# Compressed pages turned by VectorE in 32 by 32 squares: values early in an iteration, the next sample's keys at its end

### What is the reference?

```python
# per sample n (the same function also runs once on the prompt's own 512 rows):
rows = cache_kv_cmp[page_table[n]].reshape(2048, 2, 4, 64)    # token, key/value, head, dim
# blocks of 32 tokens, a new one every 16 tokens: 127 blocks; for c = key, value:
hid = silu(block.reshape(32 * 64) @ cmp_w1[c] + cmp_b1[c])     # 2048 -> 128
out = hid @ cmp_w2[c]                                          # 128 -> 64; keys are then normed and turned by rope
# the queries score the 127 compressed keys; the scores choose 64-token blocks of the past;
# attention over compressed, chosen and window rows is added with gates
```

### What does the change do?

The rows of a sample are gathered in four transfers, so that the partitions hold groups of 4 tokens; VectorE turns them by 32 by 32 transposes straight from `stage` to `xt`, 4 instructions of 128 by 1024 elements for keys and 4 for values. TensorE's turns, ScalarE's and VectorE's copies of them, and GpSimd's copies to `pieces` go. Keys and values have an `xt` each. VectorE turns the values of sample n+1 early in iteration n (two instructions after the compressed keys are done, two after the maximum of the window scores), and the keys of sample n+2 at its end. The order of the rows on the partitions changes with it, so `cmp_w1` is loaded in 16 transfers in place of 2, and a second table of indices (`quarters`) is loaded from the page table in 16 transfers beside the 8 that were there. The prompt's own rows are turned in the same way by 2 instructions. The diff, cut to its core:

```diff
+def load_w1(sp, I, w1, c, loaded):
+    src = I["cmp_w1"][c].rearrange("(s a q) (b d) e -> s a d (q b) e", s=2, a=4, b=2)
+    for s in range(2):
+        for a in range(4):
+            sp.dma_start(w1[32 * a:32 * a + 32, c, 8 * s:8 * s + 8, :], src[s, a]).then_inc(loaded, 16)
+
+def turn_blocks(dve, tile, xt, c, M, t):
+    src = tile.rearrange("p (q x) -> p q x", q=4)[:, :, c * BKV * BD:(c + 1) * BKV * BD]
+    out = flat(xt, "pqhbm").rearrange("p (j m) -> p j m", m=M)[:, :, 32 * t:32 * t + 32]
+    return dve.transpose(out, src)
+
+def compress_products(pe, w1, xt, c, k, out, M):
+    for o in range(2):
+        last = pe.matmul(out, w1[:, c, o * 8 + k, :], xt[:, k // 2, :, k % 2, o:o + M - 1],
+                         start=(k == 0 and o == 0), stop=(k == 7 and o == 1))
+    return last
+
+def load_quarters(pool, I, blk, t, name, out, loaded):
+    src = I[name].rearrange("g (r q) c h d -> (g r) (q c h d)", q=4)
+    pool.indirect_dma_start(out, None, src, bass.IndirectOffsetOnAxis(ap=blk[:, t:t + 1], axis=0)).then_inc(loaded, 16)
 # projection, SyncE: the prompt's rows come back in 4 transfers of 8 KB rows, not 8 with 256 B pieces
 # prompt, SyncE
-                sp.dma_start(S.w1[:, c], I["cmp_w1"][c].rearrange("(k q) d e -> (q d) k e", q=2)).then_inc(E["w_in"], 16)
+                load_w1(sp, I, S.w1, c, E[f"w_in{c}"])
...
+            four = I["page_table"].rearrange("n (t j) -> j n t", j=4)
+            for a in range(4):
+                for j in range(4):
+                    at = 32 * a + 8 * j
+                    sp.dma_start(S.quarters[at:at + 8, :, :], four[j].partition_broadcast(8),
+                                 allow_slow_non_contiguous=True).then_inc(E["page_in"], 16)
 # prompt, GpSimd
-            pool.wait_ge(E["page_in"], 16 * (PAGE // CST))
+            pool.wait_ge(E["page_in"], 16 * (PAGE // CST + 16))
...
-            pool.wait_ge(E["xt_tr"], 16)
-            load_blocks(pool, I, S.blk, "cache_kv_cmp", S.stage[:, :], E["rows_in"])
+            pool.wait_ge(E["xt_ok"], 2)
+            for t in range(4):
+                load_quarters(pool, I, S.blk, t, "cache_kv_cmp", S.stage[:, t * QUARTER:(t + 1) * QUARTER], E["rows_in"])
 # prompt, VectorE
-            compress_dve(dve, E, 0, M, xt, kcv, ss, tmp, S.kg0, C, bank)
+            for c in range(2):
+                turn_blocks(dve, S.stage[:, 0:QUARTER], xt[:, c], c, M, 0).then_inc(E["xt_ok"], 1)
...
 # sample, GpSimd: copy_pieces is gone
             def next_rows(m):
-                pool.tensor_copy(S.blk[:, :], S.blocks[:, bass.ds(m, 1)])
+                pool.tensor_copy(S.blk[:, :], S.quarters[:, bass.ds(m, 1), :].rearrange("p o t -> p (o t)"))
                 pool.drain()
-                load_blocks(pool, I, S.blk, "cache_kv_cmp", S.stage[:, :], E["rows_in"])
+                hold(pool, E["xt_ok"], m * 2, E["pass_pool"])
+                for t in range(4):
+                    load_quarters(pool, I, S.blk, t, "cache_kv_cmp", S.stage[:, t * QUARTER:(t + 1) * QUARTER], E["rows_in"])
 # sample, TensorE
                 fill_in(0, [6, 7])
-                if with_next:
-                    turn_pieces(seg, n + 1, 1)
...
-            turn_pieces(first[0], 0, 0)
-            products(first[0], 0, range(8))
-            turn_pieces(first[0], 0, 1)
-            products(first[0], 1, range(8))
+            products(0, 0, range(8))
+            products(0, 1, range(8))
             with pe.Fori(0, NS - 1) as n:
-                turn_pieces(both(n), n + 1, 0)
-                attend(both(n), n, True)
+                attend(n, True)
 # sample, VectorE
+            def blocks_out(m, c, ts):
+                if ts[0] == 0:
+                    dve.wait_ge(E["hid_mm"], m * 2 - 1 + c)
+                    if c == 0:
+                        dve.wait_ge(E["rows_in"], m * 64)
+                for t in ts:
+                    last = turn_blocks(dve, S.stage[:, t * QUARTER:(t + 1) * QUARTER], xt[c], c, M, t)
+                if ts[-1] == 3:
+                    last.then_inc(E["xt_ok"], 1)
...
                 dve.drain().then_inc(E["kc_done"], 1)
+                if next_c1:
+                    blocks_out(n + 1, 1, (0, 1))
...
                 dve.tensor_reduce(stat[:, 0:1], s[:, 0:SEL_AT], AX.X, ALU.max, negate=True).then_inc(E["max_ok"], 1)
+                if next_c1:
+                    blocks_out(n + 1, 1, (2, 3))
...
-                if with_next:
-                    pieces_out(seg, n + 1, 1)
...
+                if next_c0:
+                    blocks_out(n + 2, 0, (0, 1, 2, 3))
...
-            pieces_out(first[0], 0, 0)
-            pieces_out(first[0], 0, 1)
-            with dve.Fori(0, NS - 1) as n:
-                pieces_out(both(n), n + 1, 0)
-                attend(both(n), n, True)
-            attend(last, NS - 1, False)
+            for c in range(2):
+                for t in range(4):
+                    last = turn_blocks(dve, S.stage[:, t * QUARTER:(t + 1) * QUARTER], xt[c], c, M, t)
+                last.then_inc(E["xt_ok"], 1)
+            blocks_out(1, 0, (0, 1, 2, 3))
+            with dve.Fori(0, NS - 2) as n:
+                attend(n, True, True)
+            attend(NS - 2, True, False)
+            attend(NS - 1, False, False)
```

More of the change, by code:

```diff
@@ L43 @@
 NSEL = PAST // SELB + 1
+QUARTER = 4 * 2 * BKV * BD
 BIG = 1e30
@@ L1281, in _ @@
             sp.wait_ge(E["outs"], 16 * (3 + 2 + NS))
[L1282 to L1285, removed]
+            src = I["o_cmp_p"].rearrange("o (m a q) c h d -> a m (o q c h d)", a=4, q=4)
+            for a in range(4):
+                sp.dma_start(S.stage[32 * a:32 * a + 32, 0:QUARTER], src[a]).then_inc(E["rows_in"], 16)
             sp.wait_ge(E["g_ok"], 5)
@@ L1549, in _ @@
                 dve.drain().then_inc(E["q_done"], 1)
[L1552 to L1588, removed]
@@ L1591, in compress_act @@
[L1591 to L1609, removed]
@@ L1612, in compress_dve @@
[L1612 to L1635, removed]
@@ new lines, in compress_products @@
+def compress_products(pe, w1, xt, c, k, out, M):
+    for o in range(2):
+        last = pe.matmul(out, w1[:, c, o * 8 + k, :], xt[:, k // 2, :, k % 2, o:o + M - 1], start=(k == 0 and o == 0),
+                         stop=(k == 7 and o == 1))
+    return last
+def load_quarters(pool, I, blk, t, name, out, loaded):
+    src = I[name].rearrange("g (r q) c h d -> (g r) (q c h d)", q=4)
+    pool.indirect_dma_start(out, None, src, bass.IndirectOffsetOnAxis(ap=blk[:, t:t + 1], axis=0)).then_inc(loaded, 16)
@@ L1755, in _ @@
             pe.transpose(bank[:, 5, 0:2], b1r[:, :], ident[0:2, 0:2]).then_inc(E["b1_tr"], 1)
-            compress_pe(pe, E, 0, M, lambda c, h: rows[:, c * BKV + h, :], xt, hid, S.w1, S.w2, kcv, bank, ident, 80)
+            n = BKV * (M - 1)
+            for c in range(2):
+                pe.wait_ge(E["xt_ok"], c + 1)
+                pe.wait_ge(E[f"w_in{c}"], 128)
+                for k in range(8):
+                    last = compress_products(pe, S.w1, xt[:, c], c, k, bank[:, 3 + 3 * c, 0:n].rearrange("p (h m) -> p h m", h=BKV), M)
+                last.then_inc(E["hid_mm"], 1)
+            pe.wait_ge(E["norm_in"], 48)
+            for c in range(2):
+                pe.wait_ge(E["hid_ok"], c + 1)
+                for h in range(BKV):
+                    at = (c * BKV + h) * BD
+                    last = pe.matmul(bank[0:M - 1, 4, at:at + BD], hid[:, c, h, :], S.w2[:, c, :], start=True, stop=True)
+            last.then_inc(E["out_mm"], 1)
             def turn_compressed():
@@ L1844, in _ @@
             act.drain()
-            compress_act(act, E, 0, M, xt, hid, S.b1, ss, bank, C("eps"))
+            for c in range(2):
+                act.wait_ge(E["hid_mm"], c + 1)
+                act.activation(hid[:, c, :, :], bank[:, 3 + 3 * c, 0:BKV * (M - 1)].rearrange("p (h m) -> p h m", h=BKV), ACT.Silu,
+                               bias=S.b1[:, c:c + 1]).then_inc(E["hid_ok"], 1)
+            act.wait_ge(E["kc_sum"], 1)
+            act.activation(ss[0:M - 1, 0:BKV], ss[0:M - 1, 0:BKV], ACT.Sqrt, scale=1.0 / BD, bias=C("eps")[0:M - 1, 0:1]).then_inc(
+                E["kc_root"], 1)
             def exps(u):
@@ L1889, in _ @@
         def _(dve):
-            compress_dve(dve, E, 0, M, xt, kcv, ss, tmp, S.kg0, C, bank)
+            for c in range(2):
+                turn_blocks(dve, S.stage[:, 0:QUARTER], xt[:, c], c, M, 0).then_inc(E["xt_ok"], 1)
+            dve.wait_ge(E["out_mm"], 1)
+            dve.tensor_copy(kcv[0:M - 1, :], bank[0:M - 1, 4, :])
+            dve.drain()
+            x = kcv[0:M - 1, 0:BKV * BD].rearrange("p (a h d) -> p a h d", a=1, h=BKV)
+            dve.wait_ge(E["norm_in"], 48)
+            norm_rope(dve, x, BKV, tmp, ss, S.kg0[0:M - 1, :], C("cos_c")[0:M - 1].unsqueeze(1),
+                      C("sin_c")[0:M - 1].unsqueeze(1), E["kc_sum"], E["kc_root"], 1)
+            dve.drain().then_inc(E["kc_done"], 1)
             dve.wait_ge(E["vcr_zero"], 1)
@@ L1978, in _, with turned_at, out_a_at, out_d_at @@
```

(134 more changed lines are left out.)

148 lines of the change are left out of this document (63 added, 85 removed).

### What did one profiled run look like?

The page is one execution under the profiler, slowest core; times in us unless marked ns, Lnnn a source line. Parts: engine busy times, 40 slices in busy tenths (PEclk is TensorE's granted clock), DMA queues, the critical chain, the costliest instruction groups (busy, mean ns, idle before and its releaser), DMA issues. The chain is left out here.

```text
span 2060.1 us, 25283 instructions
## 1 busy us (share of the span) xinstructions
PE 1909.1 (93%) x9695; PEld 1154.1 (56%) x9695; DVE 711.7 (35%) x1620; ACT 468.1 (23%) x1028; POOL 227.3 (11%) x333
## 2 busy tenths in 40 slices
PE   5779999999999999988989999689889999999878
PEld 3345646554655566447854448556555555555467
DVE  3113323423232422240121313167743444444332
ACT  1301211211121112110020011346542333333310
POOL 0000110010001001100000000034342121111000
PEclk9869999999999999999999999779899999999979
DMA  9941561345136324624211245500024444442431
GB/s 307 387 153 52 211 229 43 141 167 184 72 115 221 126 84 149 240 105 178 80 43 41 82 95 220 184 3 2 1 103 164 184 183 183 183 181 104 147 80 44
DMA packets 119390, 281.72 MB, mean 137 GB/s; under 512 B 33323, under 2 KB 41969, under 8 KB 115546
## 3 DMA queue, kind: packets, MB, share of 16 engines
q1 hardware_dynamic: 101100, 170.57, 24.8%
q0 software_dynamic: 12928, 109.54, 13.2%
q10 hardware_dynamic: 5268, 0.36, 0.2%
HBM read 227.79 MB, written 60.86 MB: 140 GB/s over the span
## 5 line engine op out<-in xcount | busy, mean ns | idle before, releaser
L2187 PE MATMUL sample_bank<-area 128*128 128x508 f32 x512 | 234.3, 600 | 4.8 <-DVE area L2428 4.8
L1080 DVE SCALAR_TENSOR_TENSOR mlstm_cring<-mlstm_cring,mlstm_cur_old,mlstm_bank 128x512 f32<-128x512 f32 x128 | 87.1, 743 | 223.4 <-PE mlstm_bank L842 223.4
L2187 PEld LDWEIGHTS sample_bank<-area 128*128 128x128 f32 x512 | 92.0, 190 | 106.6 <-issue 98.7
L1368 PE MATMUL proj_bank<-stage,area 128*128 128x512 f32 x320 | 142.6, 604 | 6.3 <-ACT area L1445 6.3
L760 PE MATMUL mlstm_bank<-h,stage 128*128 128x272 f32 x512 | 120.7, 398 | 4.1 <-SPq L648 4.1
L815 PE MATMUL mlstm_bank<-h,stage 128*128 128x272 f32 x512 | 121.2, 395 | 0.0
L826 PE MATMUL mlstm_bank<-stage,h 128*128 128x512 f32 x256 | 114.1, 599 | 0.0
L760 PEld LDWEIGHTS mlstm_bank<-h,stage 128*128 128x128 f32 x512 | 98.5, 193 | 25.3 <-SPq L648 4.2
L815 PEld LDWEIGHTS mlstm_bank<-h,stage 128*128 128x128 f32 x512 | 96.0, 190 | 27.9 <-issue 9.1
L777 PE MATMUL mlstm_bank<-stage,h 128*128 128x512 f32 x256 | 110.9, 594 | 0.0
L1368 PEld LDWEIGHTS proj_bank<-stage,area 128*128 128x128 f32 x320 | 60.9, 193 | 87.6 <-issue 86.1
(11 more groups left out here) (512 smaller groups left out, 2707.4 us busy)
## 6 DMA issues: line engine op xcount, KB each, us to landing
stage<-in_a_w_in SPq DMA_DIRECT2D x16, 2048.0 KB, 9.7
mlstm_cring<-in_state_C SPq DMA_DIRECT2D x32, 1024.0 KB, 5.5
o_Cs<-mlstm_cring POOLq DMA_DIRECT2D x32, 1024.0 KB, 4.8
stage<-in_a_ada_w SPq DMA_DIRECT2D x4, 2048.0 KB, 12.6
sample_winr<-in_cache_kv_win SPq DMA_DIRECT2D x8, 1024.0 KB, 5.3
o_win_s<-in_cache_kv_win SPq DMA_DIRECT2D x1, 8128.0 KB
stage<-in_w_kv SPq DMA_DIRECT2D x3, 2048.0 KB, 8.9
act_scratch<-mlstm_szt POOLq DMA_DIRECT2D x4, 1088.0 KB, 6.5
```

The lines of the kernel that those rows point to most:

```text
L1080: dve.scalar_tensor_tensor(c, c, cur_old[:, n:n + 1], bank[:, b_big("outer", n * KH + k), :], ALU.mult, ALU.add).then_inc(E["c_new"], 1)
L1368: last = pe.matmul(o, h[:, k, a * P:(a + 1) * P], w[:, k, :], start=(k == 0), stop=(k == KD - 1))
L2187: t = pe.matmul(out, S.w1[:, c, o * 8 + k, :], xt[:, k, :, o:o + M - 1], start=(k == 0 and o == 0), stop=(k == 7 and o == 1))
```

### How fast was the old version?

| quantity | before |
|---|---|
| time, median of 3 runs | 2064.43 us (2060.93 to 2064.79) |
| the profiled execution's own time | 2061.87 us |
| its span in the trace | 2060.1 us |
| mean granted TensorE clock | 0.952 of full speed |
| TensorE busy | 1909.1 us (93%) |
| VectorE busy | 711.7 us (35%) |
| ScalarE busy | 468.1 us (23%) |
| GpSimd busy | 227.3 us (11%) |

### What was predicted before the run?

The prediction took TensorE to bound the sample loop. Loop 29 us plus sample-phase start 15 us minus prompt phase 11 us gave 33 us off 2064.4: 2031 us, between 2008 and 2056.

### Did it help?

Run time went down by 1.8%.

The changed kernel takes 2027.59 us (median of 4 runs, 2023.08 to 2028.35) against 2063.19 us before (the median with a fourth run; 2064.43 us stands ahead of the prediction): a ratio of 0.9824, with a 95% interval of 0.9806 to 0.9842. That is 35.6 us less. The profiled execution took 2027.2 us.

What follows compares the result with a forecast made beforehand.

Steps and rivals of the forecast that it cites:

- TensorE's turns: Sample loop: two sets of turns like the one of 3.98 us leave TensorE, about 8 us of work per iteration.
- The silu wait that the turns had covered: Sample loop: output products must now wait for ScalarE's silu, which the key turns used to hide, about 1.3 us.
- The value turns ahead of the key copies: Sample loop: four VectorE turns at 1.25 us delay copies for the first scores 5 us; TensorE feels about 2.7.
- The key turns at the end: End of each sample-loop iteration: VectorE's key turns hide under the last products; no cost given.
- The loop: Seven sample-loop iterations: some 4 us saved in each, 29 us in all.
- The sample phase's start: Up to the first output products: TensorE waits for VectorE's turns and the gather, yet goes on about 15 us sooner.
- The prompt phase: More page-table and weight transfers push GpSimd's start to perhaps 1350, less the shorter compression's gain: 11 us lost.
- The strongest rival: VectorE turns cost 2.5 us, cancelling each iteration's saving; the kernel ends near 2072 us; slower had chance 0.09.

### Why was the prediction right?

The forecast was 2031 us, 33 us less; measured were 2027.59 us, 35.6 us less. The main cause is the one forecast: TensorE bounds the sample loop, and the change takes its turns of the pages off it. The period of the loop fell from 52.38 to 47.10 us, and with nothing but 64 unread turns a period put back on TensorE it was 53.06 us, and the kernel took 2070.29 us. The terms, one by one:

- **TensorE's turns: forecast 8 us a period, measured 7.7 us.** Before, the two blocks kept TensorE from its next work for 3.9 and 3.8 us. Put back without their copies they took 3.6 and 3.5 us; as they hid the silu wait again, the period grew by 6.0 us. What went with them, the copies and the waits for these, was worth about 1.1 us a period in the stretches of that run, and the forecast had no term for it.
- **The silu wait that the turns had covered: forecast 1.3 us, measured 0.9 us.** The bracket shows 0.78 us of idle time ahead of the output products; the stretch that lost 3.8 us of turns became 2.9 us shorter.
- **The value turns ahead of the key copies: forecast 2.7 us, measured 1.8 us.** The stretch in which they stand grew from 5.53 to 7.34 us; with VectorE's value turns left out it was 5.72 us and the kernel took 2012.59 us. The forecast took one wait behind 5 us of turns; in the run TensorE met three short ones, 0.51, 0.90 and 0.28 us.
- **The key turns at the end: forecast hidden, and they were.** They ended more than a microsecond before the output products could start.
- **The loop: forecast 29 us, measured 33.75 us.** The two costs, the silu wait and the value turns, were sized too high, by 1.3 us a period together, and the forecast's own terms give 28 us, not 29. Six periods gave 5.28 us each, the seventh 2.1 us, since one of its two blocks of turns was not there before either.
- **The sample phase's start: forecast 15 us, measured 11.1 us.** The step that failed was the path. The forecast let TensorE wait for VectorE's first eight turns, then for the gather, which "may land a few us earlier", then for four turns more. In the run TensorE waited only for the first four turns, 5.41 us into the phase, and then the 64 products of sample 0 set the time. The gather landed later, 32.0 us into the phase and not 29.6 us, but the first output products do not need it, and the products that do had no wait for it. The 11.1 us are 16.0 us of TensorE's turns and their waits less three costs: the first wait was 2.3 us longer (5.41 against 3.13 us), the key products took 15.46 us at a granted clock of 0.89 in place of 13.70 us at 1.00, and the silu wait that the turns had covered came with 0.9 us. That the size came near is luck: the chain that gave 15 us was not the one that ran.
- **The prompt phase: forecast 11 us lost, measured 9.9 us.** GpSimd began to weigh the probabilities 13.5 us later in the phase, where the forecast had 13 us. The scores behind the compression began 7 us sooner, and TensorE then waited 17.81 us for GpSimd, which waited for the second index table. With that table loaded in the projection phase by GpSimd the prompt phase took 215.35 us in place of 234.31 us (224.43 us before) and the kernel 2007.58 us, so the table's wait was all of this loss.
- **Not forecast:** in the last sample TensorE waited 5.26 us for the gathered rows of the chosen blocks, 2.6 us more than before, and the last stretch became 2.75 us longer. The 2.45 us gained ahead of the prompt phase are not the change's: ScalarE's steps in the projection phase already ran 2.9 us earlier before the first transfer that the change touches there, and runs that share that code began the prompt phase anywhere from 1300.64 to 1305.11 us.

The strongest rival, a turn at 2.5 us, fell: a turn of 128 by 1024 elements took 1.20 us (median 1204 ns). The price had been read from VectorE's reduction of 1056 elements, 1.25 us, which passes about as many elements per lane. The Trainium skill says in "Vector Engine (DVE) Microarchitecture Reference", section 3.8, The reshape front-end and per-opcode configuration, that the 32 by 32 transpose sustains one element per cycle and lane; the two durations agree with that, as the transpose takes no longer per element than a plain pass.

### What carries over to other kernels?

Work taken off the engine that bounds a loop is worth its time there less the waits it had covered; look up at each old place what ended just behind it, and at each new place whose copy now comes later. A move from TensorE to a mostly idle VectorE paid 5.3 of 7.7 us a period; where in VectorE's order the work stood was worth 15.9 us in all between two places. A side table that a new layout needs can cost as much as half of the gain (18.6 us beside 35.6 us here): let an engine issue its transfers that is idle for long enough, well ahead of the first wait for it.

### What did the runs show of the hardware?

- **Small transfers can hold the engine that issues them.** Sixteen transfers of 1 KB each, in pieces of 4 bytes, took SyncE 16.81 us to issue; issued by ScalarE beside a large copy between buffers in HBM, two of them held it for 27.43 us, and the others took 0.28 to 2.58 us each. Issued by GpSimd while it was idle they took the wait out of the prompt phase, and the projection phase ended within the spread of the other runs but for 1.1 us. Whether the large copy made the difference on ScalarE was not tried; beside the same copy one transfer on SyncE's queue took 36.30 us to issue in the changed kernel. The Trainium skill has in "DMA: Bandwidth & Descriptors", section Rules for kernel authors, that a last dimension that is not contiguous becomes one descriptor per element; the trace agrees, as SyncE's queue moved 5304 packets of 0.07 MB in all from 1319.2 to 1342 us, and 16 transfers of 256 elements are 4096. The issue time does not follow from that alone, since the same transfer took 0.28 us at other moments.
- **A short wait of TensorE cost its clock as well.** With the value turns put late, TensorE idled 2.72 us in each of the seven periods, and the eight products after it, 3.67 us at full clock, took 5.07 to 6.72 us. The granted clock over them was 0.71 (5.08 us), between the levels of 1.2 and 2.4 GHz, and 0.54 (6.65 us), close to the lower one. After waits of 0.3 to 0.9 us in the changed kernel's loop the granted clock of the period stayed at 1.00.
- **A gather can start late with its index ready.** At the start of the sample phase GpSimd copied the index at 1538.11 us and VectorE freed the buffer at 1545.95 us, but the gather went out at 1552.89 us, 15.8 us after the gather of the chosen rows; with the table on GpSimd's queue it was 15.9 us. In the loop the same gather followed the last value turn after 0.9 us. In the kernel before, the two gathers stood 15.7 us apart at the same place. In all three kernels GpSimd drains its pipeline between the two gathers, and the gather of the chosen rows takes about as long to land (median 14.6 us before, 14.9 us after), so the drain may wait for it; that was not tried. No TensorE time hung on it here.
